# Routing of an expert-choice layer on eight cores: a bfloat16 selection mask, two-part slot numbers, and later tables for experts 1 and 2

**Profiler page.** How to read it: one execution, slowest core, us unless ns; L and a number is a source line. 1 busy time by engine, 2 the same in 40 slices (tenths; PEclk the granted TensorE clock), 3 DMA queues, 4 the chain that set the end, 5 groups by cost and what they waited for, 6 DMA issues and landing times.

```text
span 2253.8 us, 43707 instructions; the slowest of 8 cores (2219.3 to 2253.8 us)
## 1 busy us (share of the span) xinstructions
PE 2039.9 (91%) x15061; PEld 1122.0 (50%) x15061; DVE 925.7 (41%) x1518; ACT 986.2 (44%) x1691; POOL 597.3 (27%) x706
## 2 busy tenths in 40 slices
PE   5999997899999998878889999539999999999997
PEld 5954443356444454444456666324444444444443
DVE  4568993441000035444467776562223222322210
ACT  6567776752223346665544444312223222322232
POOL 4246661111111100111133332222123222222221
PEclk9999999999999979988899999659999999999999
DMA  9669999999999996877866775745769989899994
GB/s 251 181 86 135 146 143 147 151 144 136 179 163 166 162 194 132 181 90 167 130 106 218 248 246 172 205 94 144 212 187 166 268 156 241 205 184 212 237 169 70
DMA packets 168228, 384.43 MB, mean 171 GB/s; under 512 B 14928, under 2 KB 58192, under 8 KB 157520
## 3 DMA queue, kind: packets, MB, share of 16 engines
q0 software_dynamic: 85856, 170.53, 52.7%
q1 hardware_dynamic: 69776, 198.53, 31.8%
q10 hardware_dynamic: 12384, 12.58, 1.7%
HBM read 401.09 MB, written 163.58 MB: 251 GB/s over the span
## 4 chain that ended last, share of the span: by engine, by line
PE 78%; DMA 6%; DVE 5%; issue 5%; ACT 4%; another core or an unknown queue 1%; DVEq 0%; POOL 0%; ACTq 0%; POOLq 0%; SPq 0%
PE ps_psA L496 17%; PE ps_psG L1751 10%; PE ps_psG L1771 10%; PE ps_psG L1757 10%; PE ps_psA L492 5%; PE ps_psX L1350 5%; DMA sgT<-sb_stg 3%; PE ps_psE L1367 2%; PE ps_sps L880 2%; PE ps_sps L875 2%; PE ps_spn L1126 2%; DMA vn<-sb_vst 1%; PE ps_msps L588 1%; PE ps_tpF L1338 1%
## 5 line engine op out<-in xcount | busy, mean ns | idle before, releaser
L496 PE MATMUL ps_psA<-sb_hT,sb_wbf 128*128 128x512 bf16 x2304 | 528.4, 381 | 30.4 <-DMA sb_wbf<-w_in 21.7
L496 PEld LDWEIGHTS ps_psA<-sb_hT,sb_wbf 128*128 128x128 bf16 x2304 | 224.9, 98 | 298.3 <-issue 40.4
L1838 DVE TENSOR_TENSOR sb_actT<-sb_sa,ps_psG 128x512 bf16<-128x512 f32 x128 | 88.0, 688 | 486.2 <-PE ps_psG L1757 463.7
L1751 PE MATMUL ps_psG<-sb_xinT,sb_wgu 128*128 128x512 bf16 x1024 | 243.5, 381 | 1.1 <-DVE sb_xinT L1817 1.1
L1757 PE MATMUL ps_psG<-sb_xinT,sb_wgu 128*128 128x512 bf16 x1024 | 242.0, 379 | 0.0
L1771 PE MATMUL ps_psG<-sb_wdn,sb_actT 128*128 128x512 bf16 x1024 | 223.6, 379 | 1.2 <-DVE sb_actT L1838 1.2
L1796 ACT ACTIVATE sb_sa<-ps_psG 128x512 f32<-128x512 f32 x128 | 76.4, 597 | 317.5 <-PE ps_psG L1751 306.0
L1684 POOL DMA_INDIRECT out<-sb_yst,sb_idx_all x64 | 102.1, 1596 | 306.3 <-ACT sb_yst L1808 281.2
L1757 PEld LDWEIGHTS ps_psG<-sb_xinT,sb_wgu 128*128 128x128 bf16 x1024 | 100.3, 98 | 121.2 <-issue 0.8
L492 PE MATMUL ps_psA<-sb_wbf,sb_hT 128*128 128x256 bf16 x1280 | 148.8, 277 | 11.8 <-DMA sb_wbf<-w_in 5.6
L1751 PEld LDWEIGHTS ps_psG<-sb_xinT,sb_wgu 128*128 128x128 bf16 x1024 | 99.4, 98 | 119.5 <-issue 3.0
(11 more groups left out here) (165 smaller groups left out, 3129.4 us busy)
## 6 DMA issues: line engine op xcount, KB each, us to landing
sb_wgu<-wcv SPq DMA_DIRECT2D x40, 1024.0 KB
sb_xt<-x SPq DMA_DIRECT2D x64, 512.0 KB, 6.7
wcv<-w_gate POOLq DMA_DIRECT2D x80, 256.0 KB, 18.3
qkT<-sb_stg SPq DMA_DIRECT2D x80, 256.0 KB, 15.9
wcv<-w_up POOLq DMA_DIRECT2D x80, 256.0 KB, 17.8
wcv<-w_down POOLq DMA_DIRECT2D x80, 256.0 KB, 17.2
sb_wdn<-wcv SPq DMA_DIRECT2D x20, 1024.0 KB
sgT<-sb_stg SPq DMA_DIRECT2D x64, 256.0 KB, 16.9
```

What stands on the lines that cost most here:

```text
L496: ins = e.matmul(ps[:], lhsT=wb_[:, c, j * 128:(j + 1) * 128], rhs=hT[:, c, tb * 512:(tb + 1) * 512], start=(c == 0), stop=(c == 7))
L1751: ins = e.matmul(pa[:], lhsT=wgu[2 * k_][:, c, fsl], rhs=xT[:, c, :], start=(c == 0), stop=(c == 7))
```

**Timings so far.**

| what | value |
|---|---|
| time, median of 3 runs | 2246.97 us (2242.8 to 2247.85) |
| profiled execution: span of its slowest core (its own time is not listed apart) | 2253.8 us, core 1 |
| spans of the 8 cores in it | 2219.3 to 2253.8 us |
| TensorE busy over the span | 2039.9 us (91%) |
| 1410 to 1525 us: TensorE busy, granted clock | 49.87 us of 115, 0.58 |
| 1525 to 1610 us: TensorE busy, granted clock | 83.40 us of 85, 0.98 |
| 1610 to 2253 us: TensorE busy, granted clock | 621.76 us of 643, 1.00 |
| idle of TensorE just before L1751, whole span | 1.1 us, ended by VectorE (L1817) |
| table load of ScalarE before the exponential (L1532) | 1.28 us, starting at 1433.15 |
| the 32 matmuls that contract one expert's table (L1634, expert 1) | 1.00 us, starting at 1510.76 |
| eight products 128x512 of expert 0 at full clock, in the chain of waits (L1751) | 1.73 us |
| the two short VectorE passes behind `He` (L1610, L1613) | 0.29 and 0.82 us |
| an issue of a gather (L1674), median of 64 | 0.95 us |
| a VectorE pass over 4 columns (L1623) | 0.17 us |
| a VectorE evacuation of 512 f32 columns (L1495) | 0.69 us |

**Computes.**

```python
def expert_choice_ffn(h, w_router, w_gate, w_up, w_down):
    B, S, D = h.shape                                   # 8, 4096, 1024
    cap = (EC_CAPACITY_FACTOR * S) // N_EXPERTS         # 512
    logits = jnp.einsum('bsd,de->bse', h, w_router).astype(jnp.float32)
    aff = jax.nn.softmax(logits, axis=-1)
    gates, idx = lax.top_k(aff.transpose(0, 2, 1), cap)
    ...
    xin = h_flat[flat]                                  # gather of 512 rows for each expert
    a = jnp.einsum('becd,edf->becf', xin, w_gate)
    u = jnp.einsum('becd,edf->becf', xin, w_up)
    y = jnp.einsum('becf,efd->becd', jax.nn.silu(a) * u, w_down)
    y = y * gates[..., None].astype(y.dtype)
    out = jnp.zeros((B * S, D), y.dtype).at[flat.reshape(-1)].add(y.reshape(-1, D))
```

**Patch.** The mask `sel` becomes bfloat16, as do the two constant matrices that it is multiplied with; the second one holds (p < q) - 1, so that its product already has the mask's own count taken off. The slot numbers take eight VectorE passes where they took ten. They are made for expert 0 alone first (32 of 512 columns), and for experts 1 to 15 after expert 0's indices. VectorE copies expert 0's transposed rows before it makes expert 1's table. The contraction of expert 1's table stands after the second column block of expert 0's products, that of expert 2 after the last one; the copies and index passes that belong to them move likewise. The softmax's product now reads in transposed order and writes in order. ScalarE does a one-column exponential as soon as it reaches the stage.

```diff
-B_IDENT, B_BONES, B_RMAT, B_ONES, B_DMASK = 0, 128, 256, 384, 512
+B_IDENT, B_BONES, B_RMAT, B_ONES, B_PRE, B_DMASK = 0, 128, 256, 384, 512, 640
...
-    c[:, C_TRIU:C_TRIU + 128] = (p[:, None] < p[None, :])
+    b[:, B_PRE:B_PRE + 128] = (p[:, None] < p[None, :]) - 1.0
...
-        sel = at("sel", M_X + 26 * K, [128, 512], F32)
+        sel = at("sel", M_X + 26 * K, [128, 512], BF16)
...
-            e.tensor_tensor(out=affT[:].rearrange("p e i -> p i e"), in0=sh[:],
-                            in1=sm[:, :, None].to_broadcast([128, NT, NE]), op=ALU.mult).then_inc(f_aff, 1)
+            e.tensor_tensor(out=affT[:], in0=sh[:].rearrange("p i e -> p e i"),
+                            in1=sm[:, None, :].to_broadcast([128, NE, NT]), op=ALU.mult).then_inc(f_aff, 1)
...
+            F_slots(e, step, 0, 1)
+
+        def F_slots(e, step, x0, x1):
+
+            h = slice(x0 * NT, x1 * NT)
+            step(e.tensor_tensor_scan(out=csum[:, h], data0=cst[:, C_RESET + x0 * NT:C_RESET + x1 * NT], data1=ccp[:, h],
                                       initial=0.0, op0=ALU.mult, op1=ALU.add))
-            step(e.tensor_tensor(out=slot[:], in0=csum[:], in1=ccp[:], op=ALU.subtract))
-            e.wait_ge(f_pp, 2)
-            step(e.tensor_tensor(out=slot[:], in0=slot[:], in1=ppp[:], op=ALU.add))
-            step(e.scalar_tensor_tensor(out=ltb[:], in0=slot[:], scalar=float(CAP), in1=sel[:], op0=ALU.is_lt, op1=ALU.mult))
-            step(e.scalar_tensor_tensor(out=slotm[:], in0=slot[:], scalar=1.0, in1=ltb[:], op0=ALU.add, op1=ALU.mult))
-            step(e.tensor_scalar(out=sli[:], in0=slotm[:], scalar1=-1.0, scalar2=None, op0=ALU.add))
...
+            step(e.tensor_tensor(out=slot[:, h], in0=csum[:, h], in1=ppp[:, h], op=ALU.add))
+            step(e.scalar_tensor_tensor(out=ltb[:, h], in0=slot[:, h], scalar=float(CAP), in1=sel[:, h], op0=ALU.is_lt, op1=ALU.mult))
+            step(e.scalar_tensor_tensor(out=sli[:, h], in0=slot[:, h], scalar=4.0, in1=ltb[:, h], op0=ALU.add, op1=ALU.mult))
...
         def F_act(e):
+            e.activation(out=warm[:], in_=cst[:, C_CAP:C_CAP + 1], func=AF.Exp, scale=-1.0)
...
-            e.matmul(ccp[:], lhsT=ones_f, rhs=sel[:], start=True, stop=True).then_inc(f_pp, 1)
-            e.matmul(ppp[:], lhsT=triu_f, rhs=sel[:], start=True, stop=True).then_inc(f_pp, 1)
+            e.matmul(ccp[:], lhsT=ones_b, rhs=sel[:], start=True, stop=True)
+            e.matmul(ppp[:], lhsT=pre_b, rhs=sel[:], start=True, stop=True).then_inc(f_pp, 1)
...
         def G_pe(e):
             G_compact_pe(e, 0)
-            G_compact_pe(e, 1)
             G_tr_pe(e, 0)
...
+                        if x == 0 and fh == 0 and fc == 1:
+                            G_compact_pe(e, 1)
-                    if fh == 0 and x + 2 < NE:
+                    if fh == (x == 0) and x + 2 < NE:
                         G_compact_pe(e, x + 2)
...
             G_compact_act(e, 0)
-            G_compact_act(e, 1)
             tr_copies(0)
...
-                    if fh == 1 and x + 2 < NE:
+                    if fh == 1 and x >= 1 and x + 2 < NE:
                         G_compact_act(e, x + 2)
...
+                        if x == 0 and fh == 0 and fc == 2:
+                            G_compact_act(e, 1)
+                if x == 0:
+                    G_compact_act(e, 2)
...
             G_compact_dve(e, 0)
             G_index_dve(e, 0)
+            F_slots(e, step, 1, NE)
+            tr_copies(0)
             G_compact_dve(e, 1)
-            G_index_dve(e, 1)
-            G_compact_dve(e, 2)
-            tr_copies(0)
...
-                    if fh == 1 and x + 2 < NE:
+                    if fh == 1 and x >= 1 and x + 2 < NE:
                         G_index_dve(e, x + 2)
+                    if fh == 1 and x == 0:
+                        G_compact_dve(e, 2)
...
+                        if x == 0 and fh == 0 and fc == 2:
+                            G_index_dve(e, 1)
+                if x == 0:
+                    G_index_dve(e, 2)
                 if x + 1 < NE:
                     tr_copies(x + 1)
```

More of the change, by code:

```diff
@@ L37 @@
 NA_ECOLS = 22 * (24 + 31 + 23)
-C_IDENT, C_ONES, C_TRIU = 0, 128, 256
-C_IOTA = 384
-C_CAP = C_IOTA + 128
+C_IDENT = 0
+C_IOTA = 128
+C_CAP = C_IOTA + 129 + 3
 C_RESET = C_CAP + 32
@@ L47 @@
 C_TOTAL = C_B8N + 128
-B_IDENT, B_BONES, B_RMAT, B_ONES, B_DMASK = 0, 128, 256, 384, 512
-B_TOTAL = 1024
+B_IDENT, B_BONES, B_RMAT, B_ONES, B_PRE, B_DMASK = 0, 128, 256, 384, 512, 640
+B_TOTAL = 640 + 512
 def host_consts():
@@ L66, in host_consts @@
     b[:, B_RMAT:B_RMAT + 128] = R
-    c[:, C_ONES:C_ONES + 128] = 1.0
-    c[:, C_TRIU:C_TRIU + 128] = (p[:, None] < p[None, :])
+    b[:, B_PRE:B_PRE + 128] = (p[:, None] < p[None, :]) - 1.0
     pk = p[:, None]
@@ L72, in host_consts @@
     b[:, B_DMASK:B_DMASK + 512] = (((q2 >= pk) & (q2 - pk <= 128)) - 1.0) * 30000.0
-    c[:, C_IOTA:C_IOTA + 128] = np.arange(128)[None, :]
+    c[:, C_IOTA:C_IOTA + 129] = np.arange(129)[None, :]
     c[:, C_CAP:C_CAP + 32] = 256.0
@@ L211, in build_program @@
         ident_f = cst[:, C_IDENT:C_IDENT + 128]
-        ones_f = cst[:, C_ONES:C_ONES + 128]
-        triu_f = cst[:, C_TRIU:C_TRIU + 128]
+        ones_b = cstb[:, B_ONES:B_ONES + 128]
+        pre_b = cstb[:, B_PRE:B_PRE + 128]
         const_ld = sem("const_ld")
@@ L1425, in build_program @@
         slb = at("slb", M_S + 20 * K, [128, 512], BF16)
-        iob = at("iob", M_S + 21 * K, [128, 128], BF16)
-        Le = at("Le", M_S + 21 * K + 256, [128, NT, 4], BF16)
-        LVe = at("LVe", M_S + 21 * K + 512, [128, NT, 4, 5], BF16)
+        iob = at("iob", M_S + 21 * K, [128, 129], BF16)
+        Le = at("Le", M_S + 21 * K + 288, [128, NT, 4], BF16)
+        LVe = at("LVe", M_S + 21 * K + 544, [128, NT, 4, 5], BF16)
         idf = ring_at("idf", M_S + 23 * K, 2, [128, 4], F32)
@@ L1436, in build_program @@
         cntp = at("cntp", M_X + 16 * K + 352, [128, 2], F32)
+        warm = at("warm", M_X + 16 * K + 416, [128, 1], F32)
         cnta = at("cnta", M_X + 16 * K + 384, [128, 1], F32)
@@ L1446, in build_program @@
         ltb = at("ltb", M_W, [128, 512], F32)
-        slotm = at("slotm", M_W + 2 * K, [128, 512], F32)
         r1 = at("r1", M_W + 4 * K, [128, 512], F32)
@@ L1469, in build_program @@
         f_pool = sem("f_pool")
+        nv = [0]
         def F_dve(e):
-            nv = [0]
             def step(ins):
@@ L1515, in F_dve @@
             e.wait_ge(f_pp, 1)
-            step(e.tensor_tensor_scan(out=csum[:], data0=cst[:, C_RESET:C_RESET + 512], data1=ccp[:],
+            F_slots(e, step, 0, 1)
+        def F_slots(e, step, x0, x1):
+            h = slice(x0 * NT, x1 * NT)
+            step(e.tensor_tensor_scan(out=csum[:, h], data0=cst[:, C_RESET + x0 * NT:C_RESET + x1 * NT], data1=ccp[:, h],
                                       initial=0.0, op0=ALU.mult, op1=ALU.add))
-            step(e.tensor_tensor(out=slot[:], in0=csum[:], in1=ccp[:], op=ALU.subtract))
-            e.wait_ge(f_pp, 2)
-            step(e.tensor_tensor(out=slot[:], in0=slot[:], in1=ppp[:], op=ALU.add))
-            step(e.scalar_tensor_tensor(out=ltb[:], in0=slot[:], scalar=float(CAP), in1=sel[:], op0=ALU.is_lt, op1=ALU.mult))
-            step(e.scalar_tensor_tensor(out=slotm[:], in0=slot[:], scalar=1.0, in1=ltb[:], op0=ALU.add, op1=ALU.mult))
-            step(e.tensor_scalar(out=sli[:], in0=slotm[:], scalar1=-1.0, scalar2=None, op0=ALU.add))
[L1524 to L1528, removed]
+            step(e.tensor_tensor(out=slot[:, h], in0=csum[:, h], in1=ppp[:, h], op=ALU.add))
+            step(e.scalar_tensor_tensor(out=ltb[:, h], in0=slot[:, h], scalar=float(CAP), in1=sel[:, h], op0=ALU.is_lt, op1=ALU.mult))
+            step(e.scalar_tensor_tensor(out=sli[:, h], in0=slot[:, h], scalar=4.0, in1=ltb[:, h], op0=ALU.add, op1=ALU.mult))
+            step(e.tensor_scalar(out=shi[:, h], in0=sli[:, h], scalar1=2, scalar2=None, op0=ALU.arith_shift_right))
+            step(e.tensor_copy(out=shb[:, h], in_=shi[:, h]))
+            step(e.tensor_scalar(out=shi[:, h], in0=sli[:, h], scalar1=3, scalar2=None, op0=ALU.bitwise_and))
+            step(e.tensor_copy(out=slb[:, h], in_=shi[:, h]))
         def F_act(e):
+            e.activation(out=warm[:], in_=cst[:, C_CAP:C_CAP + 1], func=AF.Exp, scale=-1.0)
             e.wait_ge(f_v, 2)
@@ L1543, in F_pool @@
             e.wait_ge(const_ld, 16)
-            e.tensor_copy(out=iob[:], in_=cst[:, C_IOTA:C_IOTA + 128]).then_inc(f_pool, 1)
+            e.tensor_copy(out=iob[:], in_=cst[:, C_IOTA:C_IOTA + 129]).then_inc(f_pool, 1)
             e.tensor_copy(out=vals[:, :, :, 0], in_=cst[:, C_TOK:C_TOK + 32][:, None, :].to_broadcast([128, NE, NT])).then_inc(f_pool, 1)
@@ L1607, in G_compact_dve @@
                 e.wait_ge(g_cp, x)
-            e.tensor_tensor(out=He[:], in0=iob[:, None, :].to_broadcast([128, NT, 128]),
+            if x == 0:
+                e.wait_ge(f_pool, 8)
```

(10 more changed lines are left out.)

**Forecast.** One dependent chain without overlap, from last logits to expert 0's first product, was taken as the bound, with TensorE 97% busy behind it. Savings of 14 us, less 1.0 added, net 13 to 14: 2232 us, range 2226 to 2239.

**Outcome.** Faster: a run takes 0.62% less time than it did.

The changed kernel took 2224.09 us (median of 6 runs, 2222.82 to 2235.81); the kernel before took 2244.89 us beside it (median of 6, 2234.04 to 2336.54). The two medians lie 20.8 us apart, but the change is read from the ratio. It is 0.9938, with a 95% interval of 0.9914 to 0.9962: 14 us faster, between 8.5 and 19. The profiled execution has a span of 2222.3 us on its slowest core, core 6, and of 2194.5 to 2222.3 us over the cores.

A forecast was written before the change was run, and what follows sets the result against it.

The forecast's parts named there:

- a stall that the sum left out: Start of the routing: something holds VectorE in the three-column pass of 2.68 us; left out, perhaps some gain on top.
- the start of the routing: Logits to affinities: early exponential takes the 1.28 us table load out, in-order affinity write saves 1.8; say 2.5 us less.
- Counting in bfloat16: Mask to slots: two bfloat16 products need about 1.3 us where VectorE waited 2.30 for float32 counts; 1 us less.
- Eight passes over 32 columns instead of ten over 512: Scan to expert 0's table: 7.3 us falls to 2.7 with eight passes over 32 columns; 4.6 us less.
- The gather: Indices to products: first gather issue falls from 4.98 us to 1 to 2, beside shorter slot passes; 3.5 us less.
- The copies behind expert 2's table: Before expert 0's products: TensorE no longer waits 2.41 us for a VectorE copy behind expert 2's table; 2.4 us less.
- Expert 1's contraction inside the products: Expert 1's contraction now falls inside TensorE's products for expert 0; 1.0 us added.
- The strongest way to slower: Expert 1's table and gather overrun expert 0's 28 us of products; TensorE waits, clock falls, some 18 us: 2251; slower 0.03.

**Why the prediction was right, and which of its steps were not.**

The forecast was 2232 us, in a range of 2226 to 2239: a sum of 13 to 14 us less than before, and a little more for a stall that the sum left out. The kernel took 2224.09 us against 2244.89 beside it, a ratio of 0.9938 (0.9914 to 0.9962): 14 us less. The direction was right, and so was the mechanism but for the start of the routing. The ratio applied to the 2246.97 us from which the forecast started gives 2233 us, inside the range; the median of the changed kernel lies 2 us under the range, and the runs of the kernel before scatter too, from 2234 to 2248 us. That the number came so close is in part luck: in the traces the same terms sum to 10.8 us where the forecast had 13, and 1.9 of the missing 2.2 us are missing at the start of the routing.

The main cause: expert 0's first product comes earlier. On the mean of eight cores the way from the last logits to that product fell from 93.70 to 81.70 us, while the time from there to the end hardly changed, 728.91 against 730.15. The chain had no overlap, and the products behind it run on as before, so 10.8 of the 12.0 us that were cut from it reached the end. Most of it is order: with the cheaper passes alone the way takes 90.76 us, with the tables of experts 1 and 2 moved into expert 0's products as well 84.73, and with expert 0's slots split off too 81.70.

Step by step:

- Counting in bfloat16, forecast 1 us less: 2.97 to 1.93 us from mask to scan. Right.
- Eight passes over 32 columns instead of ten over 512, forecast 4.6 less: 7.29 to 2.44 us. Right. But with the slots split and the tables left in front the product came only 0.25 us earlier: TensorE then stood 12.99 us in front of expert 1's table (core 4). The gain is real only because the tables moved.
- The start of the routing, forecast 2.5 less: this step failed, the stretch gave 0.6 us (11.48 to 10.91). The early exponential gave its 1.3 us (6.03 to 4.70). The rest was put on the strided write of the affinities, 2.45 us against 0.69 for another pass, and what held the three-column pass behind it was left out of the sum. With GpSimd's casts out of the way that pass takes 1.02 us in either order, so the 2.45 was mostly a wait for a cast. In both kernels the casts begin about 6.0 us after the copy of the logits, and VectorE, now earlier, met more of them: the three-column pass rose from 2.68 to 4.53 us, and in both it ended 0.03 us after the last of these casts. With the casts started later the pass takes 0.18 us and the way to the product 77.56 us, 4 us that the change leaves unused.
- The gather, forecast 3.5 less: 12.61 to 8.00 us from first issue to transposes, so 4.6. The mechanism was right, an issue beside a table takes 4.98 us and otherwise about 1. The size was off because before the change, on two of eight cores, the fourth issue was held as well, by expert 2's table, for 5.14 us; on the six others the stretch fell from 11.6 to 8.0 us.
- The copies behind expert 2's table, forecast 2.4 less: 6.14 to 5.22 us, so 0.9. The term was mis-sized: the 2.41 us wait was that of the profile's slowest core, core 1. Before the change the stretch took 6.5 to 7.7 us on cores 0 to 3 and 4.8 to 5.6 on cores 4 to 7; after it 4.8 to 5.6 on all. On cores 0 to 3 ScalarE's copy of expert 1's result began 3.4 to 4.2 us after the start of the contraction, on the others 1.1 us (the run with the tables put in front again shows the same). Expert 2's table came later with it and stood beside the transposes; on cores 4 and 6 it came early enough to hold the fourth gather issue instead. What ScalarE waited for there (the row says "remote") no run settles. Gather and copies together fell by 5.5 us, against 5.9 forecast. The rows are from cores 1 and 4 of the kernel before:

```profile
...
1510.76 1.00 PE L1634 MATMUL ps_cpsb<-sb_LVe,sb_He 128*128 128x20 bf16 x32 [7.10 <-DVE sb_LVe L1613]
...
1515.00 0.18 ACT L1642 COPY sb_csb<-ps_cpsb 128x20 f32<-128x20 f32 x1 [11.07 <-remote]
...
1516.20 4.42 DVE L1608 TENSOR_TENSOR sb_He<-sb_iob,sb_shb 128x4096 bf16<-128x4096 bf16 x1
...
```

```profile
...
1490.96 1.00 PE L1634 MATMUL ps_cpsb<-sb_LVe,sb_He 128*128 128x20 bf16 x32 [7.11 <-DVE sb_LVe L1613]
...
1492.06 0.18 ACT L1642 COPY sb_csb<-ps_cpsb 128x20 f32<-128x20 f32 x1 [7.94 <-PE ps_cpsb L1634]
...
```

- Expert 1's contraction inside the products, forecast 1.0 more: it takes 0.95 us there, and the stretch to the end grew by 1.2. That is not more than its spread: the four other executions with this order took 728.44 to 729.44 us, and the two others with the old order 728.98 and 729.24. Most of the spread is TensorE's clock. With half of the time that TensorE was granted half clock (1.2 GHz) taken off this stretch, an estimate of what that time cost, the three executions with the old order take 724.2 to 724.3 us and the five with the new one 725.1 to 725.5: about 1 us more, as forecast. In the changed kernel's trace core 6 is granted half clock over the first 4 us of products, and core 7 full clock (2.4 GHz). The two rows below (the windows view, one core each; columns are the stretch, its length, busy time and instructions of TensorE, its weight loads, VectorE, ScalarE and GpSimd, then granted clock, DMA share and GB/s) show it: 4.00 us busy for 10 matmuls against 19.

```profile
...
1492.00:1496.00 4.00, 4.00 (x10) 1.41 (x11) 4.00 (x2) 0.37 (x1) 0.00 (x0) 0.51 0.01 4
...
```

```profile
...
1472.80:1476.80 4.00, 4.00 (x19) 1.83 (x20) 4.00 (x2) 1.88 (x2) 0.00 (x0) 1.00 0.02 4
...
```

- The strongest way to slower, tables and gather that do not fit into expert 0's products: they fit. Although one issue of expert 1's gather was held for 4.99 us, the last began at 1515.02, and the transposes began at 1523.15 with no wait (core 6). On no core did TensorE wait for more than 0.2 us in all between expert 0's first product and these transposes.

On the holds the Trainium skill, "SBUF — State Buffer", section "Who interferes with whom", says that VectorE and GpSimd share one pair of ports, that a VectorE instruction with two inputs in SBUF contends with a GpSimd instruction that reads SBUF, and that the one that comes second fully blocks. The trace agrees for the gather: the table has two SBUF inputs and lasts 4.43 us, and the issue, which reads its indices from SBUF, starts just after it and takes 4.98. The three-column pass has a single SBUF input. It came second to GpSimd, and the trace shows a wait of more than one instruction's length: the pass took 4.53 us, through three casts of 1.65 to 1.70 us.

The traces and the runs differ: from the logits on the traces show 10.8 us, and the ratio of the runs 14 (8.5 to 19). The metric is the slowest of eight cores, and the scatter of the earlier stages decides which core that is. On the mean of the eight cores the six runs of the changed kernel spanned 2210.0 us, and the nine runs of the kernel before that enter the ratios of the experiments 2222.6: 12.6 us. With the cheaper passes alone it was 2220.3 us, 2.2 less, against 2.9 in the traces and 6 by the ratio (0.9973, 0.9944 to 1.0002).

Ahead of the routing the cores of one execution differ by 17 to 39 us at the last logits, and the one trace of the kernel before reaches them at 1412.2 us on average, the changed kernel's at 1396.1. Most of these 16 us is TensorE's clock: up to that point it was granted half clock for 103 us on the mean core of the kernel before, and for 74 us after. If half of that time was lost, which is an estimate, the clock accounts for 14 of the 16 us. With constants of the old length the gain was not smaller (0.9925, 0.9884 to 0.9966), so the runs give no sign that the constants matter. Whether a microsecond or two ahead of the routing belong to the change stays open.

**What to carry to other kernels.**

When one engine prepares the next items of a loop ahead of the first, read what the first item's own steps wait for: work moved off that engine gains little as long as another engine's program still has the later items in front. Splitting off expert 0's slots was worth 0.25 us with the later tables in front and 3.0 us with them moved. A pass that takes several times as long as a similar one may be waiting for a neighbour, so move the neighbour away in a run before counting on a better access pattern. To compare two kernels whose early stages scatter, measure from the last common point, on all cores, and look at the granted clock ahead of it.

**What the runs showed of the hardware.**

- VectorE's single-input pass over three columns took 4.53 us behind three GpSimd casts in a row and ended only with the last of them; it took 0.18 us without them. On all eight cores of the changed kernel it lay between 4.525 and 4.545 us.
- An indirect gather issued by GpSimd is held for as long as a VectorE pass with two bfloat16 inputs in SBUF runs. In the eight traces 120 issues began 0.1 to 1.0 us into such a pass of 4.43 us; they took 4.22 to 5.14 us, and each ended 0.8 to 0.9 us after the pass. The 44 that began 0.2 to 0.6 us ahead of one took 0.95 us, and those that met none 0.94 to 1.26.
